# A hybrid decoder layer on eight cores: memory projections moved into tile 0's xBC stage, x rows ahead of the casts, a final norm row by row

## The chip, the cores and the metric

The kernel runs on all 8 cores of one Trainium2 chip. Each core takes one prompt (2048 tokens) and 16 of the 128 sample tokens; the cores share nothing but the memory. The metric is the device time in microseconds of the slowest core.

## What is computed

One layer of a hybrid decoder and a final norm. The reference, cut to what matters here:

```
mem_n = rmsnorm(mem_prompt, norm_mem_w)                 # 256 rows x 1024
mk = mem_n @ w_mem_k                                     # 256 x 1024, an output too
mv = mem_n @ w_mem_v                                     # 256 x 1024, an output too
x += mixer(rmsnorm(x, norm_mix_w), mk, mv)               # conv branch, SSD branch, attention into mk/mv
x += (silu(n @ w_gate) * (n @ w_up)) @ w_down            # n = rmsnorm(x, norm_ffn_w)
y = rmsnorm(x, norm_final_w)                             # prompt rows and sample rows
```

The mixer projects the normed rows into dt, xBC (24 blocks of 128 columns, each followed by a causal convolution of width 4), z, q, the conv branch and gates. Keys and values of the memory (mk, mv) are first read by the attention, after the xBC stage.

## The kernel before

The 2048 tokens are worked through in four tiles of 512 (NT = 4). One list, ORDER, made by program_order() and tile_order(t), holds named steps; each engine walks through the same list and executes its part of each step, so ORDER fixes the order on every engine, and semaphores tie the engines together.

Ahead of tile 0 stand the memory steps: the norm of two blocks of 128 memory rows (norm_rows: nsq is Square with a sum on ScalarE, nvr the Ln and Exp that make the factor, nxm the multiply on VectorE; norm_turn: nxn the transposes on TensorE, nev the copy to SBUF), then mk (cbk, mc), mkT (the keys transposed, four blocks) and mv, each on a weight slab of 1024 x 512. The norms of x rows ("mix") and of the sample's rows ("smix") stand between. The transposed rows are in G1, both for the memory and for the prompt.

A tile begins with dt, then 24 blocks xb (c) of the xBC projection: 8 matmuls of 512 columns, ScalarE copies to a buffer, VectorE makes four diagonals dg, TensorE runs the convolution cv (c - 1), ScalarE applies Silu, TensorE transposes xT (c - 2). In tile 0 the sample's tokens use the same weights (s_xb, s_dt).

Weights come as slabs of up to 1 MB (bf16) into three slots, WR[0] to WR[2], in the order LOADS. In tile 0 they are cast from f32 by DMAs that GpSimd issues (line 1890, queue q0); every second one is also stored back as bf16 (wsc, line 2035) and read from there later. The load of slab i + 2 stands at the first step of slab i and waits until slab i - 1, which had its slot, is used up, so loads run at most two slabs ahead. SP issues all plain loads and stores (queue q1, line 2009 for the loads) in program order: at the start constants, memory rows, norm weights, four x rows, the sample's row. GpSimd issues two casts and the dtw load at once, and a third cast as soon as the constants are converted. dgA, 24 diagonals for the conv branch, is built by VectorE after the last mv.

At the end, "dn" adds the down projection to X, and final_norm(t) squares all rows (fsq), makes all factors at once (fvr) and multiplies (fin) into two buffers ostg, from which SP stores. In the last tile the sample's rows are the fifth, j = 4, their down projection comes after the prompt's.

Of the kernel before, what the change touches and what calls it, by code (L numbers as in the profile page):

```python
# [12 lines left out]
D = 1024  # L13
# [59 lines left out]
LOADS = [("mem", k) for k in MEM_SLABS] + [(t, k) for t in range(NT) for k in (LATER_SLABS if t else TILE_SLABS)]  # L73
# [163 lines left out]
def tile_order(t):  # L237
    o = [("dt", t)]
    for c in range(24):
        o.append(("xb", t, c))  # L240
        if t == 0 and c % 4 == 3:
            o.append(("s_xb", c // 4))
        if t == 0 and 4 <= c < 9:
            o.append(("s_dt", c - 3))
# [75 lines left out]

def final_norm(t):
    return [("fsq", t, j) for j in range(4 + (t == NT - 1))] + [("fvr", t)] + [("fin", t, j) for j in range(4 + (t == NT - 1))]


def program_order():
    o = norm_rows("mem", 0, range(2)) + norm_turn("mem", 0, range(2)) + norm_rows("smix", 0, (0,)) + norm_rows("mix", 0, range(3))
    for cbk in range(2):
        o += [("mk", cbk, mc) for mc in range(2)] + [("mkT", cbk, b) for b in range(4)]
        if cbk == 0:
            o += norm_turn("smix", 0, (0,)) + norm_rows("mix", 0, (3,))  # L330
    o += [("mv", cbk, mc) for cbk in range(2) for mc in range(2)]
# [12 lines left out]
NRM_USES = [("mem", 0), ("mix", 0)] + [(k, t + (k == "mix")) for t in range(NT) for k in ("ffn", "mix", "fin") if (k, t) != ("mix", NT - 1)]  # L344
# [80 lines left out]
def build():  # L425
# [266 lines left out]
    def pe_program(eng):  # L692
# [48 lines left out]
        for at_step[0], step in enumerate(ORDER):  # L741
            kind = step[0]
            if kind == "nxn":
# [4 lines left out]
                bank = take((6, 7) if late else R8, ("n", nid), (ev, nid // 2 + 1))  # L748
# [5 lines left out]
            elif kind in ("mk", "mv"):  # L754
# [4 lines left out]
                bank = take(R8, step, (S("mem_cp"), n + 1))  # L759
                for k in range(8):  # L760
                    ins = pe.eng.matmul(bank[:, :], G1[:, k, mc * 128:(mc + 1) * 128], w3[:, k, :], start=k == 0, stop=k == 7)
# [3 lines left out]
            elif kind == "mkT":  # L765
# [3 lines left out]
                bank = take(R8, step, (S("KT"), n + 1))  # L769
                proj512(bank, w3, bb * 128, 0, 256).then_inc(S("mkT_mm"), 1)  # L770
# [235 lines left out]
            elif kind == "dn":  # L1006
# [3 lines left out]
                for q, (k0, kn) in enumerate(DSPLIT):  # L1010
                    w3 = slab(t, ("d", cbk, q))[:, 0:kn * 512].rearrange("p (k c) -> p k c", k=kn)
                    for j in range(4):
# [4 lines left out]
                    if t == NT - 1:  # L1017
# [152 lines left out]
    def act_program(eng):  # L1170
# [17 lines left out]
        for step in ORDER:  # L1188
            kind = step[0]
            if kind == "nsq":  # L1190
# [3 lines left out]
                src = {"mix": Xn[:, j, :], "smix": xs0, "sffn": xs1}.get(which, X[:, j, :])  # L1194
# [20 lines left out]
            elif kind == "nev":  # L1215
# [6 lines left out]
                if step[1][0] == "s":  # L1222
                    copy(SG1[:], fap(pT[:, 0:1], [[128, 8], [1, NSB]])).then_inc(S("g1a"), 1)
                else:
                    copy(G1[:, :, j * 128:(j + 1) * 128], pT[:, 0:1024].rearrange("p (k t) -> p k t", k=8)).then_inc(S("g1a"), 1)
# [192 lines left out]
            elif kind == "fvr":  # L1418
                t = step[1]
                act.after_step()  # L1420
                rstd(fst[:, 5:10], fst[:, 0:5], D).then_inc(S("frs"), 1)
# [62 lines left out]
    def dve_program(eng):  # L1484
# [23 lines left out]

        h8 = "p (h q) -> p h q"
# [15 lines left out]
        for step in ORDER:  # L1525
            kind = step[0]
            if kind == "nxm":
# [3 lines left out]
                src = {"mix": Xn[:, j, :], "smix": xs0, "sffn": xs1}.get(which, X[:, j, :])  # L1531
# [4 lines left out]
            elif kind == "nev":  # L1536
# [8 lines left out]
                else:  # L1545
                    dve.eng.tensor_copy(G1[:, :, j * 128:(j + 1) * 128], pT[:, 0:1024].rearrange("p (k t) -> p k t", k=8)).then_inc(S("g1d"), 1)
# [4 lines left out]
            elif kind == "mv":  # L1551
# [19 lines left out]
            elif kind == "xb":  # L1571
# [6 lines left out]
                diag(dg[n % 2], cw[:, c, :], 4).then_inc(S("dg"), 1)  # L1578
                dve.wait_ge(S("dg"), n + 1)
# [170 lines left out]
            elif kind == "dn":  # L1750
                _, t, cbk = step
                for j in range(4):
                    dve.wait_ge(S("dn_mm"), t * 8 + cbk * 4 + j + 1)
                    xj = X[:, j, cbk * 512:(cbk + 1) * 512]
                    tt(xj, xj, BANK[("dn", t, cbk, j)][:, :], ALU.add).then_inc(S("dn"), 1)
                if t == NT - 1:
                    dve.wait_ge(S("s_slab"), V_SLAB[(t, ("d", cbk, 2))])
                    xj = xs1[:, cbk * 512:(cbk + 1) * 512]
                    milestone(tt(xj, xj, BANK[("s_d", cbk)][0:NSB, :], ALU.add))
# [117 lines left out]
    def pool_program(eng):  # L1877
# [127 lines left out]
    def sp_program(eng):  # L2005
# [51 lines left out]
        for step in ORDER:  # L2057
# [7 lines left out]
            if kind == "gate" and step[2:] == (1, 2):  # L2065
# [3 lines left out]
                sp.wait_ge(S("nxm"), NORM_NO[("mix", t, 3)] + 1)  # L2069
# [200 lines left out]
```

## Time and profile before

| | |
|---|---|
| median of 3 runs | 2047.09 us (2045.72 to 2049.63) |
| the profiled execution | 2037.04 us |
| its span, slowest core | 2035.4 us (cores 2014.9 to 2035.4) |
| TensorE matmul busy | 1846.8 us, 91% |
| VectorE, ScalarE, GpSimd busy | 985.6, 898.7, 429.6 us |
| chain that ended last | PE 72%, DMA 13%, DVE 6% |

In the rows, PE is TensorE's matmuls, PEld its weight loads, DVE VectorE, ACT ScalarE, POOL GpSimd, SPq the queue of SP; ps is a PSUM bank. The time in brackets is how long the engine had been idle and what ended that. Times count from the start of the span. PEclk is the granted share of TensorE's clock.

### The profile page before, as it was taken

Reading aid. Unit: us, or ns where it says so; the run is one execution under the profiler, and the core shown is the slowest. Engines: PE = TensorE matmul, PEld = TensorE weight load, DVE = VectorE, ACT = ScalarE, POOL = GpSimd, SP = SyncE. Lnnn points to the kernel's source line nnn. Section 1 sums busy time; section 2 is a strip of 40 time slices with the busy share of each in tenths; the row PEclk is TensorE's granted clock in tenths of the full one; section 3 lists DMA queues with packets and bytes.
Section 4 is the critical chain, followed back from the end, with each engine's and each line's share of the span. In section 5 each row is a group of like instructions: output and inputs, shape, how many; then the busy total and the mean of one; then the engine's idle time right before and its main releaser. Section 6 shows DMA issues by size and latency. Waiting matters only on the chain.

```text
span 2035.4 us, 36974 instructions; the slowest of 8 cores (2014.9 to 2035.4 us)
## 1 busy us (share of the span) xinstructions
PE 1846.8 (91%) x12042; PEld 933.3 (46%) x12258; DVE 985.6 (48%) x2208; ACT 898.7 (44%) x2034; POOL 429.6 (21%) x570
## 2 busy tenths in 40 slices
PE   3898999878889999988999999998999999998997
PEld 1454554334344554434444454444444445554642
DVE  3437787132134687524425488724424468733212
ACT  3455764123235666403517576513425567532211
POOL 0002443000000344202320144302321063310000
PEclk9998999989999999999999999999999999999998
DMA  9856777999889787888975455577985333265553
GB/s 202 166 117 117 148 157 146 199 212 195 182 199 215 190 198 167 208 223 215 266 207 175 117 158 145 146 205 197 256 221 206 120 110 111 88 187 136 133 122 98
DMA packets 63178, 348.97 MB, mean 171 GB/s; under 512 B 7136, under 2 KB 8800, under 8 KB 36864
## 3 DMA queue, kind: packets, MB, share of 16 engines
q0 software_dynamic: 27968, 161.30, 43.4%
q1 hardware_dynamic: 35024, 185.29, 26.1%
q8 instruction: 105, 1.72, 0.3%
q14 instruction: 81, 0.66, 0.1%
HBM read 405.18 MB, written 69.56 MB: 233 GB/s over the span
## 4 chain that ended last, share of the span: by engine, by line
PE 72%; DMA 13%; DVE 6%; issue 5%; ACT 4%; DVEq 0%; POOL 0%; SPq 0%; ACTq 0%; POOLq 0%
PE ps L725 34%; DMA WR<-wpk 8%; PE ps L1014 7%; PE ps L953 5%; PE ps L815 4%; PE ps L970 4%; PE ps L797 3%; DMA wsc<-WR 2%; DMA G<-x_sample 2%; PE ps L730 2%; PE ps L980 1%; PE ps L842 1%; PE ps L840 1%; PE ps L893 1%; PE ps L807 1%
## 5 line engine op out<-in xcount | busy, mean ns | idle before, releaser
L725 PE MATMUL ps<-G,WR 128*128 128x512 bf16 (+1 forms) x4104 | 921.6, 373 | 45.1 <-DMA WR<-wpk 31.1
L725 PEld LDWEIGHTS ps<-G,WR 128*128 128x128 bf16 x4224 | 403.8, 99 | 451.3 <-issue 71.5
L1890 POOL DMA_DIRECT2D WR<-wpk x115 | 63.8, 555 | 856.8 <-PE ps L730 267.6
L1494 DVE SCALAR_TENSOR_TENSOR sA<-sA,ps 128x512 f32<-128x512 f32 x96 | 65.9, 687 | 241.1 <-PE ps L970 148.2
L1488 DVE TENSOR_TENSOR HB<-sA,ps 128x512 bf16<-128x512 f32 x88 | 60.2, 688 | 235.3 <-PE ps L725 167.6
L1299 ACT ACTIVATE Ltt<-ps,nbi 128x128 bf16<-128x128 f32 x512 | 146.1, 375 | 61.2 <-PE ps L842 60.7
L1014 PE MATMUL ps<-WR,HB 128*128 128x512 bf16 x688 | 155.3, 383 | 9.9 <-DMA WR<-wpk 6.1
L1408 ACT ACTIVATE sA<-ps 128x512 f32<-128x512 f32 x88 | 52.1, 596 | 172.8 <-PE ps L725 172.6
L953 PE MATMUL ps<-G,WR 128*128 128x512 bf16 x502 | 119.3, 379 | 5.9 <-DVE G L1719 4.6
L815 PE MATMUL ps<-WR,G 128*128 128x512 bf16 x495 | 118.2, 386 | 1.1 <-issue 0.2
L970 PE MATMUL ps<-YN,WR 128*128 128x512 bf16 x502 | 117.3, 384 | 0.7 <-issue 0.2
L1014 PEld LDWEIGHTS ps<-WR,HB 128*128 128x128 bf16 x704 | 68.5, 99 | 94.5 <-issue 16.2
L797 PE MATMUL ps<-xb,dg 128*128 128x512 bf16 x366 | 97.5, 384 | 3.0 <-DVE dg L1491 1.3
L1174 ACT ACTIVATE G<-ps 128x512 bf16<-128x512 f32 (+2 forms) x69 | 47.7, 711 | 114.5 <-PE ps L752 81.7
L1488 DVE TENSOR_TENSOR X<-X,ps 128x512 f32<-128x512 f32 x32 | 22.0, 688 | 149.4 <-PE ps L1014 149.4
L1581 DVE COPY histB<-xb 128x3 bf16<-128x3 bf16 x96 | 19.7, 205 | 137.3 <-ACT xb L1174 135.2
L1923 POOL TENSOR_TENSOR xddt<-HB,dsd 128x512 bf16<-128x512 bf16 x64 | 67.5, 1054 | 82.3 <-DVE Btok L1591 73.7
L1394 ACT ACTIVATE sA<-ps 128x512 f32<-128x512 f32 x64 | 38.2, 597 | 105.3 <-PE ps L725 76.7
L1174 ACT ACTIVATE xb<-ps 128x512 bf16<-128x512 f32 x96 | 57.6, 600 | 60.3 <-PE ps L725 60.1
L1488 DVE TENSOR_TENSOR MCt<-Ltt,MCt 128x512 bf16<-128x512 bf16 x128 | 77.0, 601 | 7.9 <-ACT Ltt L1299 7.8
L1939 POOL TENSOR_TENSOR gst<-gst,eps 128x1 f32<-128x1 f32 x64 | 13.5, 211 | 316.1 <-ACT ynbt L1313 316.1
L970 PEld LDWEIGHTS ps<-YN,WR 128*128 128x128 bf16 x512 | 51.0, 100 | 63.4 <-issue 5.2
(253 smaller groups left out, 2734.0 us busy)
## 6 DMA issues: line engine op xcount, KB each, us to landing
WR<-wpk POOLq DMA_DIRECT2D x73, 1024.0 KB, 11.5
WR<-wsc SPq DMA_DIRECT2D x71, 1024.0 KB, 6.3
wsc<-WR SPq DMA_DIRECT2D x27, 1024.0 KB, 10.1
WR<-wpk POOLq DMA_DIRECT2D x32, 768.0 KB, 9.7
WR<-wsc SPq DMA_DIRECT2D x32, 768.0 KB, 5.2
G<-st_ssmT POOLq DMA_DIRECT2D x12, 1024.0 KB, 12.1
sssmT<-G POOLq DMA_DIRECT2D x12, 1024.0 KB, 9.2
wsc<-WR SPq DMA_DIRECT2D x12, 768.0 KB, 7.8
```

The lines of the kernel that those rows point to most:

```text
L725: ins = pe.eng.matmul(bank[:, t0:t0 + cn], w3[:, k, c0:c0 + 128], G1[:, k, t0:t0 + cn], start=k == 0, stop=k == 7)
L797: ins = pe.eng.matmul(bank[:, :], dg[n % 2][:, k, :], xb[n % 2][:, k:k + T], start=k == 0, stop=k == 3)
L815: ins = pe.eng.matmul(bank[:, :], G1[:, k, j * 128:(j + 1) * 128], w3[:, k, :], start=k == 0, stop=k == 7)
L953: ins = pe.eng.matmul(bank[:, :], w3[:, k, :], src[:, k, :], start=k == 0, stop=k == 7)
L970: ins = pe.eng.matmul(bank[:, :], w3[:, k, :], YN[:, k, :], start=k == 0, stop=k == 15)
L1014: ins = pe.eng.matmul(banks[j][:, :], hT_v[:, k0 + k, j * 128:(j + 1) * 128], w3[:, k, :], start=k0 + k == 0, stop=k0 + k == 21)
L1174: return act.eng.activation(out=out, in_=in_, func=AF.Copy, scale=scale)
L1299: ins = act.eng.activation(out=Lt[n % 3][:, hh, :], in_=BANK[step][:, hh * 128:(hh + 1) * 128], func=AF.Exp, bias=nbi[:, h0 + hh:h0 + hh + 1])
L1488: return dve.eng.tensor_tensor(out=out, in0=in0, in1=in1, op=op)
L1494: return dve.eng.scalar_tensor_tensor(out=out, in0=in0, scalar=scalar, in1=in1, op0=op0, op1=op1)
L1890: eng.dma_start(out=WR[i % NSLOT][:, 0:n], in_=src).then_inc(loaded(i)[0], 16)
L1923: eng.tensor_tensor(out=xdd[n % 2].rearrange(h8, h=8), in0=xs_v[:, j, g * 512:(g + 1) * 512].rearrange(h8, h=8), in1=fap(dsd4[:, j, g * 8: ...
```

## The change

It has three parts.

The memory work moves. Its norm stands at block 5 of tile 0's xBC stage (transposes at block 6), mk and mkT after blocks 7 and 11, mv after blocks 15 and 19. LOADS puts each of the four memory slabs behind the xBC slab before it. The memory rows now land in Xn after x rows 0 and 1 are read, their transposed form goes to G2, and the banks are taken from the seven that tile 0 uses. The sample's norm is transposed at block 2. dgA is built three diagonals at a time in blocks 8 to 15.

The start is ordered anew. SP loads x row 0, norm weights, x rows 1 to 3, the sample's row, and then, once rows 0 and 1 are multiplied, the memory rows. GpSimd issues the dtw load and one cast, waits for x row 3, then issues the other casts.

The last final norm goes row by row: the sample's down projection of the last third stands ahead of the prompt's, and for j in 4, 0, 1, 2, 3 come its add (dna), Square, factor and, with a delay, the multiply, in place in X, from where it is stored.

```
 def tile_order(t):
@@
+        if t == 0 and c == 2:
+            o += norm_turn("smix", 0, (0,))
+        if t == 0 and c == 6:
+            o += norm_turn("mem", 0, range(2))
         if t == 0 and c % 4 == 3:
             o.append(("s_xb", c // 4))
+            if c in (7, 11):
+                o += [("mk", c // 4 - 1, mc) for mc in range(2)] + [("mkT", c // 4 - 1, b) for b in range(4)]
+            elif c in (15, 19):
+                o += [("mv", c // 4 - 3, mc) for mc in range(2)]
@@
         if c == 5:
             o.append(("acs2", t))
+            if t == 0:
+                o += norm_rows("mem", 0, range(2))
@@
+LAST = (4, 0, 1, 2, 3)
 def final_norm(t):
+    if t == NT - 1:
+        o = []
+        for j in LAST:
+            o += [("dna", t, j), ("fsq", t, j), ("fvr", t, j)] + [("fin", t, LAST[LAST.index(j) - 1])] * (0 <= j < 2)
+        return o + [("fin", t, j) for j in (1, 2, 3)]
@@ def program_order():
-    o = norm_rows("mem", 0, range(2)) + norm_turn("mem", 0, range(2)) + norm_rows("smix", 0, (0,)) + norm_rows("mix", 0, range(3))
...
+    o = norm_rows("mix", 0, range(4)) + norm_turn("mix", 0, range(4)) + norm_rows("smix", 0, (0,))
@@ LOADS
+for _n, _k in enumerate((("mk", 0), ("mk", 1), ("mv", 0), ("mv", 1))):
+    LOADS.insert(2 + 2 * _n, ("mem", _k))
@@ VectorE, xb
+                if t == 0 and 8 <= c < 16:
+                    diag(dgA[:, c - 8], scw[:, c - 8, :], 3)
@@ GpSimd, start
-        for i in range(NSLOT - 1):
-            cast_load(i)
...
+        cast_load(0)
+        pool.wait_ge(S("xn_ld3"), 16)
+        for i in range(1, NSLOT - 1):
+            cast_load(i)
@@ SP, start
-        for j in range(2):
-            load(X[:, j, :], memin[j * 128:(j + 1) * 128, :], "x_ld%d" % j)
+        load_xn(0, 0)
         load_nrm(0)
-        for j in range(4):
+        for j in range(1, 4):
             load_xn(0, j)
         load(xs0, xs_in, "xs_ld")
-        next_nrm("mem", 0, "nxm", 2)
+        sp.wait_ge(S("nxm"), 2)
+        for j in range(2):
+            load(Xn[:, j, :], memin[j * 128:(j + 1) * 128, :], "x_ld%d" % j)
+        next_nrm("mix", 0, "nxm", NORM_NO[("smix", 0, 0)] + 1)
@@ TensorE, dn
+                    early = t == NT - 1 and cbk == 1 and q == 2
+                    if early:
+                        for k in range(kn):
+                            last = pe.eng.matmul(BANK[("s_d", cbk)][0:NSB, :], hTs[:, k0 + k, :], w3[:, k, :], start=k0 + k == 0, stop=k0 + k == 21)
+                        s_slab(last, t, ("d", cbk, q))
```

TensorE, xBC blocks 6 to 8 of tile 0 (L725 a block's projection, L797 the convolution, L807 the transposes, L730 the sample's part), before:

```order
30 L797 MATMUL ps<-xb,dg 128x512 x4
31 L807 MATMUL ps<-cstb,sCt 128x128 x4
32 L725 MATMUL ps<-G,WR 128x512 x8
33 L797 MATMUL ps<-xb,dg 128x512 x4
34 L807 MATMUL ps<-cstb,sCt 128x128 x4
35 L725 MATMUL ps<-G,WR 128x512 x8
36 L730 MATMUL ps<-SG,WR 128x16 x32
37 L797 MATMUL ps<-xb,dg 128x512 x4
38 L807 MATMUL ps<-cstb,sCt 128x128 x4
```

and now (L739, L813, L823, L744; L766 are norm transposes, L775 and L785 the projections mk and mkT):

```order
25 L739 MATMUL ps<-G,WR 128x512 x8
26 L766 MATMUL ps<-cstb,Ltt 128x128 x8
27 L766 MATMUL ps<-cstb,xddt 128x128 x8
28 L813 MATMUL ps<-xb,dg 128x512 x4
29 L823 MATMUL ps<-cstb,sCt 128x128 x4
30 L739 MATMUL ps<-G,WR 128x512 x8
31 L744 MATMUL ps<-SG,WR 128x16 x32
32 L775 MATMUL ps<-WR,G 128x512 x16
33 L785 MATMUL ps<-G,WR 128x256 x32
34 L813 MATMUL ps<-xb,dg 128x512 x4
```

Behind block 6 stand now 16 transposes of the memory rows, and behind the sample's part of block 7 the 48 matmuls of mk and mkT.

ScalarE, block 5 of the same stage, before (L1424 and L1426 the sample's dt, L1283 and L1285 the decays, L1262 Silu, L1174 a copy):

```order
42 L1174 ACTIVATE xb<-ps 128x512
43 L1424 ACTIVATE X<-X 16x32
44 L1426 ACTIVATE X<-X 16x32
45 L1283 ACTIVATE eac<-acs 128x256
46 L1285 ACTIVATE dsd<-dsd 128x128
47 L1262 ACTIVATE sCt<-ps,cons 128x512
48 L1174 ACTIVATE xb<-ps 128x512
```

and now (L1227 Square of a memory row, L1199 and L1201 its factor):

```order
32 L1195 ACTIVATE xb<-ps 128x512
33 L1450 ACTIVATE X<-X 16x32
34 L1452 ACTIVATE X<-X 16x32
35 L1304 ACTIVATE eac<-acs 128x256
36 L1306 ACTIVATE dsd<-dsd 128x128
37 L1227 ACTIVATE yb,nst<-YN 128x1024
38 L1199 ACTIVATE nst<-nst,epsc 128x1
39 L1201 ACTIVATE nst<-nst 128x1
40 L1227 ACTIVATE yb,nst<-YN 128x1024
41 L1199 ACTIVATE nst<-nst,epsc 128x1
42 L1201 ACTIVATE nst<-nst 128x1
43 L1283 ACTIVATE sCt<-ps,cons 128x512
44 L1195 ACTIVATE xb<-ps 128x512
```

Six instructions stand now between the decays and the next Silu.

VectorE, the end of the program, before (L1488 adds the down projection, L1494 the final multiply):

```order
1620 L1488 TENSOR_TENSOR X<-X,ps 128x512 x4
1621 L1488 TENSOR_TENSOR YN<-YN,ps 16x512
1622 L1488 TENSOR_TENSOR X<-X,ps 128x512 x4
1623 L1488 TENSOR_TENSOR YN<-YN,ps 16x512
1624 L1494 SCALAR_TENSOR_TENSOR ostg<-X,fst,MCt 128x1024 x4
1625 L1494 SCALAR_TENSOR_TENSOR YN<-YN,fst,MCt 16x1024
```

and now (L1514 and L1520):

```order
1628 L1514 TENSOR_TENSOR X<-X,ps 128x512 x4
1629 L1514 TENSOR_TENSOR YN<-YN,ps 16x512 x2
1630 L1514 TENSOR_TENSOR X<-X,ps 128x512
1631 L1520 SCALAR_TENSOR_TENSOR YN<-YN,fst,MCt 16x1024
1632 L1514 TENSOR_TENSOR X<-X,ps 128x512
1633 L1520 SCALAR_TENSOR_TENSOR X<-X,fst,MCt 128x1024
1634 L1514 TENSOR_TENSOR X<-X,ps 128x512 x2
1635 L1520 SCALAR_TENSOR_TENSOR X<-X,fst,MCt 128x1024 x3
```

The sample's add moved ahead of the second four, and the multiplies stand between and behind the adds.

## Rows read from the trace of the kernel before

**Rows 1.** Timeline: start us, us, engine, line, operation, out<-in, count, [idle before <-releaser].

```profile
3.39 2.88 SPq L2009 DMA_DIRECT2D YN<-x_prompt  x4
...
28.41 1.28 DVE L1494 SCALAR_TENSOR_TENSOR Ltt<-X,nst,MCt 128x1024 bf16<-128x1024 f32 x1
...
31.79 4.96 PE L761 MATMUL ps<-WR,G 128*128 128x512 bf16 x16 [0.94 <-DVE G L1546]
...
41.21 1.04 ACT L1206 ACTIVATE yb<-YN 128x1024 bf16<-128x1024 f32 x1
...
43.13 1.28 DVE L1494 SCALAR_TENSOR_TENSOR sCt<-YN,nst,MCt 128x1024 bf16<-128x1024 f32 x1 [0.45 <-ACT nst L1180]
...
44.85 1.28 DVE L1494 SCALAR_TENSOR_TENSOR ynbt<-YN,nst,MCt 128x1024 bf16<-128x1024 f32 x1 [0.44 <-ACT nst L1180]
...
62.28 3.98 DVE L1491 TENSOR_SCALAR dgA<-cstb,cons 128x128 bf16<-128x128 bf16 x24
...
67.81 1.01 PE L780 MATMUL ps<-dtw,G 128*128 128x32 bf16 x32 [4.97 <-DVE G L1546]
```

**Rows 2.** DMA issues, 0 to 180 us: transfers, KB each, median us from issue to landing.

```profile
YN<-x_prompt SPq DMA_DIRECT2D x4, 512.0 KB, 32.1
```

**Rows 3.** DMA queues: packets, MB, engine share; first 10 to 20, then 36 to 40 us.

```profile
q0 software_dynamic: 178, 1.33, 78.8%
q1 hardware_dynamic: 177, 0.66, 22.0%
...
q1 hardware_dynamic: 459, 1.37, 95.7%
```

**Rows 4.** Cast loads (line 1890) issued in 0:5, 7:8, 61:63 and 113:115 us: landing.

```profile
DMA to landing us min/median/max: 13.3/17.2/21.1
...
DMA to landing us min/median/max: 27.2/27.2/27.2
...
DMA to landing us min/median/max: 18.7/18.7/18.7
...
DMA to landing us min/median/max: 10.6/10.6/10.6
```

**Rows 5.** Windows: stretch, busy us (count) per engine, PEclk, DMA share, GB/s.

```profile
68.00:95.80 27.80, 25.20 (x213) 12.86 (x214) 11.19 (x63) 16.25 (x28) 0.53 (x1) 0.93 0.84 201
95.80:113.30 17.50, 17.38 (x128) 10.34 (x129) 4.60 (x26) 8.82 (x14) 0.53 (x1) 0.90 0.39 63
113.30:125.40 12.10, 12.05 (x97) 6.42 (x97) 4.53 (x26) 6.05 (x10) 0.53 (x1) 1.00 0.58 110
```

**Rows 6.** Chain of work that ended last: start us, us, what; one xBC block.

```profile
113.90 1.73 PE ps L725 x8
```

**Rows 7.** Timeline, blocks 5 to 9 of the xBC stage of tile 0.

```profile
90.22 1.28 ACT L1262 ACT_TABLE_LOAD   x1
...
92.35 0.38 PE L807 MATMUL ps<-cstb,sCt 128*128 128x128 bf16 x4 [1.58 <-ACT sCt L1262]
...
102.79 3.58 PE L725 MATMUL ps<-G,WR 128*128 128x512 bf16 x8
```

**Rows 8.** Windows, columns as in rows 5: the later part of tile 0.

```profile
360.00:590.00 230.00, 191.55 (x918) 89.70 (x933) 51.84 (x70) 49.55 (x82) 14.31 (x27) 0.95 0.95 201
```

**Rows 9.** Timeline, the last 16 us.

```profile
2019.19 1.68 PE L1022 MATMUL ps<-WR,YN 128*16 128x512 bf16 x7
...
2021.80 1.05 ACT L1417 ACTIVATE yb<-YN 16x1024 bf16<-16x1024 f32 x1 [0.44 <-DVE YN L1488]
...
2025.10 2.48 DVE L1494 SCALAR_TENSOR_TENSOR ostg<-X,fst,MCt 128x1024 f32<-128x1024 f32 x2 [3.44 <-ACT fst L1180]
...
2032.93 0.33 SPq L2093 DMA_DIRECT2D y_sample<-YN  x1
```

**Rows 10.** Stores of y_prompt (line 2096) in the tail: landing.

```profile
DMA to landing us min/median/max: 2.6/2.6/2.7
```

More of the change, by code:

```diff
@@ L747, in pe_program @@
                 late = step[1] == "ffn" and step[3] >= 2
-                bank = take((6, 7) if late else R8, ("n", nid), (ev, nid // 2 + 1))
+                bank = take((6, 7) if late else R7 if step[1] in ("smix", "mem") else R8, ("n", nid), (ev, nid // 2 + 1))
                 pT = bank[:].bitcast(BF16)
@@ L758, in pe_program @@
                 wait_g1("mem", 0)
-                bank = take(R8, step, (S("mem_cp"), n + 1))
+                bank = take(R7, step, (S("mem_cp"), n + 1))
                 for k in range(8):
-                    ins = pe.eng.matmul(bank[:, :], G1[:, k, mc * 128:(mc + 1) * 128], w3[:, k, :], start=k == 0, stop=k == 7)
+                    ins = pe.eng.matmul(bank[:, :], G2[:, k, mc * 128:(mc + 1) * 128], w3[:, k, :], start=k == 0, stop=k == 7)
                 ins.then_inc(S("mem_mm"), 1)
@@ L768, in pe_program @@
                 w3 = slab("mem", ("mk", cbk))[:].rearrange("p (k c) -> p k c", k=8)
-                bank = take(R8, step, (S("KT"), n + 1))
-                proj512(bank, w3, bb * 128, 0, 256).then_inc(S("mkT_mm"), 1)
+                bank = take(R7, step, (S("KT"), n + 1))
+                for k in range(8):
+                    ins = pe.eng.matmul(bank[:, 0:256], w3[:, k, bb * 128:(bb + 1) * 128], G2[:, k, 0:256], start=k == 0, stop=k == 7)
+                ins.then_inc(S("mkT_mm"), 1)
                 if bb == 3:
@@ L1016, in pe_program @@
                             ins.then_inc(S("dn_mm"), 1)
-                    if t == NT - 1:
+                    if t == NT - 1 and not early:
                         if q == 0:
@@ L1224, in act_program @@
                 else:
-                    copy(G1[:, :, j * 128:(j + 1) * 128], pT[:, 0:1024].rearrange("p (k t) -> p k t", k=8)).then_inc(S("g1a"), 1)
+                    copy((G2 if step[1] == "mem" else G1)[:, :, j * 128:(j + 1) * 128], pT[:, 0:1024].rearrange("p (k t) -> p k t", k=8)).then_inc(S("g1a"), 1)
             elif kind in ("mk", "mv"):
@@ L1420, in act_program @@
                 act.after_step()
[L1421 removed]
+                if t == NT - 1:
+                    j = step[2]
+                    P = 128 if j < 4 else NSB
+                    rstd(fst[0:P, 5 + j:6 + j], fst[0:P, j:j + 1], D).then_inc(S("frs"), 1)
+                else:
+                    rstd(fst[:, 5:10], fst[:, 0:5], D).then_inc(S("frs"), 1)
             elif kind == "s_dt" and step[1] == 2:
@@ L1751, in dve_program @@
                 _, t, cbk = step
-                for j in range(4):
[L1753 to L1759, printed above, removed]
+                if (t, cbk) != (NT - 1, 1):
+                    for j in range(4):
+                        add_down(t, cbk, j)
+                if t == NT - 1 and cbk == 0:
+                    add_sample_down(cbk)
+            elif kind == "dna":
+                _, t, j = step
+                if j == 4:
+                    add_sample_down(1)
+                else:
+                    add_down(t, 1, j)
             elif kind == "fin":
```

41 lines of the change are left out of this document (21 added, 20 removed).

## The prediction

> **What bounds the kernel now.** I read the profile in this order. First the timeline of the first 70 us. TensorE gets its first useful projection at 31.8 us, and the first instruction of tile 0, the dt projection, starts only at 67.81 us [rows 1]. Up to there the core has waited for rows to land, then worked through the memory projections with gaps, and at the end stood 5.0 us while VectorE built 24 dgA diagonals [rows 1]. Second the DMA views, to see why rows land late: the four x rows were issued at 3.4 us and landed about 32 us later [rows 2], although the plain queue alone moved 1.37 MB in 4 us (343 GB/s); beside weight casts it moved 0.66 MB in 10 us, packet for packet with the casts (177 against 178) [rows 3]. So the start is bound by what stands beside the rows in the DMA engines. Third the stage into which the projections move: in the steady part of tile 0's xBC stage TensorE is busy 12.05 of 12.10 us per slab, and the DMA engines 0.58 [rows 5]. That stage is bound by TensorE, with DMA time to spare. Later in tile 0 it is the reverse: over 360 to 590 us DMA is 0.95 busy and TensorE idles 38 of 230 us [rows 8]. Slabs are loaded at most two ahead, so a start that comes earlier moves that stretch too, and is not swallowed by it. Last the tail: TensorE ends at 2020.87 us (2019.19 + 1.68) and the span at 2035.4, 14.5 us of a serial chain [rows 9].
>
> **Part 1, start of tile 0.** Before x row 3, the plain queue now holds constants (0.40 MB), x0, the norm weights and x1 to x3 (2.6 MB), 3.0 MB in all, and one cast instead of three. The first cast issued at 1.5 us landed 13.3 us later [rows 4], now about 0.6 us later for the dtw load ahead of it, so at 15.4. Beside it the plain queue gets 0.066 MB/us, enough for constants and x0, 0.92 MB, by about 14.5. The other 2.1 MB go at 0.343 MB/us, 6.1 us, plus about 0.8 us to the semaphore: x3 lands at 21.4. From landing to the next projection: Square to VectorE's multiply 1.9 us (41.21 to 43.13), multiply to first projection 3.4 us (28.41 to 31.79, through transposes and the copy to G) [rows 1]. So dt starts at 21.4 + 5.3 = 26.7, against 67.8: **41.1 us earlier**. The sample's row, 64 KB behind x3, no longer waits 33 us but lands just after; its multiply and the four copies run beside TensorE. Bounds: x3 as early as 18 (rows and cast share without loss), as late as 26 (all of it at the mixed rate until 20 us).
>
> **Part 2, the memory work on TensorE, now inside the xBC stage.** 64 matmuls of 512 columns at 1.73 us per 8 [rows 6] are 13.8 us; 64 of 256 columns are half of that, 6.9; 24 transposes of 128 columns a quarter each, 1.3. Together **22.0 us** on the path, since nothing there is idle to hide it. The stage resumes each time from ready operands, because ScalarE (6.0 of 12.1 us busy) and VectorE (4.5) have slack [rows 5]. In that slack lie the eight copies on ScalarE, the KT and Vb casts, and the dgA diagonals, 0.5 us for each of blocks 8 to 15; the 4 us that those cost alone are gone with the old start. If the slack were gone the diagonals would cost 4 us again.
>
> **Part 3, the norm of the memory rows at block 5.** ScalarE is here already the bound: between two table loads it does the dt exponentials, the load back to Silu starts at 90.22, and TensorE waits 1.58 us for the Silu output, until 92.35 [rows 7]. Two memory rows are put between, 1.72 us each (the step from 43.13 to 44.85 [rows 1]): **3.4 us** more. Behind them wait Silu 4, the xb copy 6, VectorE's multiplies with a drain and dg diagonals behind those, and on TensorE the memory transposes, which now stand ahead of conv 5 and stop it too. The pause grows from 1.6 to about 5 us. A pause has a second price here: after a stretch of waits and of small fp32 matmuls TensorE ran eight 512-column matmuls in 3.58 us, half speed (1.2 GHz), instead of 1.73 [rows 7]. I take that once, **1.7 us**, between 0 and 3.4 (twice that long). "TensorE: Matmul & The Clock Gate" of the Trainium skill, section on HAM oscillation, says that gaps put into a running matmul loop throttle it anew each time, a rule that speaks against placing work behind a stalled norm; the slow row agrees that a restart can cost this. With the page's rule the 1.7 us stay in the sum; without it the time would be 1.7 us lower.
>
> **Part 4, casts in the stage.** Ten slabs instead of six pass, with one to three others in flight. A cast alone lands 10.6 us after issue; the third of three close ones 18.7 [rows 4]. A slot comes free two steps before the need. For xb2, mk1, xb3 and mv0 these are 19 to 26 us (6.9 for mk plus 12.1, 17.5 or more [rows 5]); for xb4, mv1 and xb5 15.5 (12.1 + 3.45), and in each 15.5 us two casts, a store and pmv outputs must pass. In busy time: 0.58 of 12.1 us is 7.0 for one cast and, half the time, a store of 1 MB (1.5 on average at 343 GB/s), so a cast is 5.5. Two are 11, store and outputs 3, about 14 of 15.5 us, near the 0.95 at which the later stretch loses 38 of 230 us [rows 8]. I take **2 us** in all, bounds 0 and 8 (three times 18.7 - 15.5, rounded down, or up with a store each). Up to here: 41.1 - 22.0 - 3.4 - 1.7 - 2 = **12.0 us** gained.
>
> **Part 5, the tail.** Before: TensorE's end 2020.87, sample add, Square at 2021.80, table load, first multiply 2025.10, an ostg buffer awaited, last multiply and store 2032.93, end 2035.4 [rows 9]. Now the sample's 7 matmuls come before the last 28, so its Square starts near 2015.7 and, by the old 3.15 us with the table load, its norm factor is ready at 2018.85. Then ScalarE needs 1.72 us per row; but VectorE works in order: the sample's multiply (1.3) holds up row 1's add, and row 0's multiply row 2's. Followed through: row 0's factor 2020.6, row 1's 2022.7, row 2's 2024.7, row 3's 2026.5; row 3's multiply ends 2027.8, its store lands 2.6 us later [rows 10] at 2030.5, and the span ends 0.6 after, 2031.1: **4.2 us** gained. Bounds 3 (stores queue up) and 6.5 (only row 3's own chain). The in-place multiply frees ostg, so the old 1.6 us buffer wait [rows 9] is gone without a new one.
>
> **Sum.** 12.0 + 4.2 = 16.2 us. The profiled execution took 2037.04 us (span 2035.4), 10 us under the median of the runs shown, 2047.09; I subtract from the median: 2030.9, say **2031 us**; a profiled run would show near 2021.
>
> **Rivals.**
> A, the forecast: the stage stays TensorE-bound but for the block-5 pause. For it: DMA only 0.58 busy there. 2026 to 2036, chance 0.60.
> B, better: no clock drop, no cast late, x3 at 18, tail 6.5: 16.2 + 1.7 + 2 + 3.4 + 2.3 = 25.6, time 2021.5. Against it: it needs all at once; half is likelier. 2021 to 2026, chance 0.17.
> C, the casts become the bound in blocks 12 to 23: 8 us or more of waits on WR, and x3 at 26 besides: 16.2 - 6 - 4.6 = 5.6, time 2041. Chance 0.14, 2036 to 2043. "DMA: Bandwidth & Descriptors" of the Trainium skill, section "Issuing engines are not separate DMA queues", says that loads from all issuing engines share the same 16 DMA engines. By that rule the casts held back at the start are not saved but come due later, which is this rival's mechanism; in the trace q0 and q1 do share the time [rows 3].
> D, nothing: x3 lands as late as now, 37 us, because the plain queue is slow at start for another reason than the casts. Then dt starts at 42.5, 25.3 - 29.1 = -3.8, and with the tail 0.4: 2046.7. Chance 0.05. Against it: 343 GB/s at 36 to 40 us.
> E, slower: each cast in the stage lands as the one issued at 7.4 us did, 27.2 us after issue [rows 4], since memory rows, history loads, stores and two casts are in flight. Each of xb4, mv1 and xb5 is then 27.2 - 15.5 = 11.7 us late, 35 us for 2: 2047.1 - 16.2 + 33 = 2064. It decides from a landing time of 15.5 + 18.2 / 3 = 21.6 us on. Chance 0.04.
>
> **How the numbers follow.** 2031 is A's. Eight in ten: A, B's and most of C's share, 2022 to 2040, which also holds the bounds of x3's landing and of the waits. Some 0.2%, 4.1 us, is what a measurement of this kernel can tell from no change. Faster by more: A, B and nearly all of C, 0.90; same: D and C's end, 0.06; slower: E, 0.04.
>
> **What would show it.** In the new profile: x3's Square near 21.5 us, dt's matmuls at 26 to 28; every slab released in blocks 16 to 23 about 12 us earlier than now; a TensorE idle of about 5 us at block 5 put down to the memory rows' multiply; waits on WR under 3 us before block 24; last store's issue about 7 us after TensorE's end. Wrong would be: dt after 35, more than 8 us of waits on WR in the stage, other idle at the eight memory steps, or a first 360-to-590 stretch that grew by what the start saved.

## Result, and the profile after

The changed kernel was timed twice, each time beside the kernel before. The ratio of its time to the kernel before was 0.9889 [0.9839, 0.9938] the first time and 0.992 [0.9906, 0.9934] the second (label e9_changed_again below). On 2047.09 us the second, the narrower, is 2030.7 us; the first is 2024.4. The profiled execution took 2030.3 us, span 2028.7, on core 1. Some executions were disturbed on one die and are left out; where the profiled one was (e4, e6, e7), its marks and rows below come from cores 4 to 7, on the other die.

The start, core 1 of the changed kernel. Timeline: start us, us, engine, line, operation, out<-in, count, [idle before <-releaser].

```profile
2.22 0.54 POOL L1931 DMA_DIRECT2D WR<-wpk  x1
2.44 0.43 SPq L2052 DMA_DIRECT2D MCt<-nrm_bc  x1
...
9.30 1.06 ACT L1227 ACTIVATE yb<-YN 128x1024 bf16<-128x1024 f32 x1 [1.62 <-DMA YN<-x_prompt]
...
19.41 1.28 DVE L1520 SCALAR_TENSOR_TENSOR ynbt<-YN,nst,MCt 128x1024 bf16<-128x1024 f32 x1 [11.18 <-DMA MCt<-nrm_bc]
20.40 1.06 ACT L1227 ACTIVATE yb<-YN 128x1024 bf16<-128x1024 f32 x1 [9.27 <-DMA YN<-x_prompt]
...
23.57 1.08 POOL L1931 DMA_DIRECT2D WR<-wpk  x2 [20.81 <-DMA YN<-x_prompt]
...
25.77 1.28 DVE L1520 SCALAR_TENSOR_TENSOR sCt<-YN,nst,MCt 128x1024 bf16<-128x1024 f32 x1 [0.44 <-ACT nst L1201]
...
29.31 1.01 PE L796 MATMUL ps<-dtw,G 128*128 128x32 bf16 x32 [1.09 <-DVE G L1582]
```

Row x0 lands at 9.2 us and its norm factor is ready by 11.2. Its multiply waits until 19.3, because the norm weights, the next on the plain queue, land only there. Row x1 lands at 20.4. The fourth row opens Pool's gate at 23.57. The dt projection stands at 29.31, where it stood at 67.81 [rows 1].

The pause at block 5, TensorE of the same execution:

```profile
55.30 0.61 PE L766 MATMUL ps<-cstb,Ltt 128*128 128x128 bf16 x8 [3.57 <-DVE Ltt L1520]
57.02 1.01 PE L766 MATMUL ps<-cstb,xddt 128*128 128x128 bf16 x8 [1.11 <-DVE xddt L1520]
57.83 1.91 PE L813 MATMUL ps<-xb,dg 128*128 128x512 bf16 x4
...
69.51 1.03 PE L813 MATMUL ps<-xb,dg 128*128 128x512 bf16 x4
```

TensorE waits 3.57 and 1.11 us for the normalized memory rows, then runs one convolution at half speed, 1.91 us where the next of its kind takes 1.03.

ScalarE in the same place shows what it waits for:

```profile
49.69 1.28 ACT L1450 ACT_TABLE_LOAD   x1
...
51.94 1.04 ACT L1227 ACTIVATE yb<-YN 128x1024 bf16<-128x1024 f32 x1
...
53.66 1.04 ACT L1227 ACTIVATE yb<-YN 128x1024 bf16<-128x1024 f32 x1
...
55.50 1.28 ACT L1283 ACT_TABLE_LOAD   x1
56.79 0.69 ACT L1283 ACTIVATE sCt<-ps,cons 128x512 bf16<-128x512 f32 x1
```

The two memory rows stand, without a gap, between dt's exponentials and the load back to Silu. This is the place of the 90.22 load in [rows 7], 3.4 us longer.

What Pool waited for before its last casts in the stage (timeline of POOL), and the DMA issues of the first 150 us (transfers, KB each, median us to landing):

```profile
94.71 0.53 POOL L1931 DMA_DIRECT2D WR<-wpk  x1 [6.43 <-PE ps L785]
112.40 1.05 POOL L1931 DMA_DIRECT2D WR<-wpk  x2 [17.17 <-DMA wsc<-WR]
122.28 0.53 POOL L1931 DMA_DIRECT2D WR<-wpk  x1 [8.82 <-PE ps L744]
```

```profile
WR<-wpk POOLq DMA_DIRECT2D x13, 1024.0 KB, 13.6
wsc<-WR SPq DMA_DIRECT2D x4, 1024.0 KB, 18.9
YN<-x_prompt SPq DMA_DIRECT2D x4, 512.0 KB, 17.9
MCt<-nrm_bc SPq DMA_DIRECT2D x2, 512.0 KB, 16.4
```

Rows x0 to x3 land 17.9 us after issue in the median, instead of 32.1 [rows 2]. At 112.4 a slot is freed late, a wait the prediction did not have. Its slab (xb3) landed at 82.1, but SP, which issues in order, came to the store of it only at 91.9, behind the outputs of mk, and the store took 20.0 us. TensorE had finished with the slab at 106.2, so the store cost this cast 5.7 us; the rest of Pool's 17.17 us of idle time is the usual wait for TensorE. Even so TensorE waited only 1.05 and 0.53 us for slabs in this stage on this core.

The tail:

```profile
2012.46 6.22 PE L1035 MATMUL ps<-WR,HB 128*128 128x512 bf16 x28
...
2013.40 1.06 ACT L1438 ACTIVATE yb<-YN 16x1024 bf16<-16x1024 f32 x1 [43.30 <-DVE YN L1514]
...
2014.62 1.28 ACT L1199 ACT_TABLE_LOAD   x1
...
2022.32 1.04 ACT L1438 ACTIVATE yb<-X 128x1024 bf16<-128x1024 f32 x1
...
2024.23 1.28 DVE L1520 SCALAR_TENSOR_TENSOR X<-X,fst,MCt 128x1024 f32<-128x1024 f32 x1 [0.43 <-ACT fst L1201]
```

TensorE ends at 2018.68, the last multiply at 2025.51, the span at 2028.7: 10.0 us of tail against 14.5 before [rows 9]. The sample's Square and the table load now lie under TensorE's last 28 matmuls.

**Where the time went.** One total of 2030 us says little: from the third mark below to TensorE's end the median core took 1649.5 us in the first profile of the changed kernel and 1640.5 in the second. So I read marks on each core and take their median: dt's first matmul; the end of tile 0's xBC stage (VectorE's copy of the last block's history); VectorE's first addition in the mixer's last projection (`HB<-sA,PTt`); TensorE's end and the span's end. "Scan" is end of stage to that addition, "tail" is TensorE's end to the span's end. The expectations quoted below call the third mark the first FFN. It is not: VectorE's first FFN multiply comes some 89 us later. The gain is the sum of what end of stage, scan and tail save against the kernel before.

```
kernel                     dt    stage end   scan   tail   gain   ratio to before, timed
before                    64.9     146.8    224.7   14.6    -
the change                28.8     136.4    219.5   10.0   20.2   0.9889 [0.9839, 0.9938]
e9_changed_again          27.7     136.2    219.5   10.0   20.4   0.992  [0.9906, 0.9934]
e1_tail_only              66.1     147.0    224.5   10.0    4.6   1.001  [0.996, 1.006]
e2_start_only             28.4     136.1    219.9   14.5   15.6   0.992  [0.9903, 0.9937]
e3_no_gate                40.3     148.5    220.1   10.0    7.5   0.9953 [0.9912, 0.9995]
e4_all_behind_x3          21.3     135.4    219.5   10.0   21.2   0.9901 [0.9885, 0.9917]
e5_turn_at_7              27.7     139.0    220.1   10.0   17.0   0.9898 [0.9844, 0.9952]
e6_before_banks_by_5      65.4     146.4    220.5   14.6    4.6   0.9948 [0.9912, 0.9985]
e7_after_banks_back       28.3     137.7    223.8   10.0   14.6   0.9939 [0.9899, 0.9979]
e8_memory_behind_cast     21.3     132.8    219.8   10.0   23.5   0.9888 [0.9846, 0.9931]
e10_memory_behind_first   21.7     132.9    219.6   10.0   23.6   0.9902 [0.9887, 0.9916]
e11_memory_behind_second  21.7     132.6    219.5   10.0   24.0   0.9921 [0.9905, 0.9938]
```

A gain of 20.2 us is 0.990 of 2047.09. It has three parts: start and stage 10.4, scan 5.2, tail 4.6. Medians of different columns can come from different cores and need not add up: the scan of the kernel before is 222.8 to 223.0 us on three cores and 224.7 to 224.8 on five. Means over the eight cores do add up, and are the better sum: 9.8, 4.2 and 4.6, together 18.6 us, and 10.2, 4.3 and 4.6, together 19.1, for e9. The scan's part is not in the forecast at all. The timed ratios agree with the marks to about 0.004 but cannot rank variants that differ by 4 us or less. The marks can, for the stretches that they cover; the one time that a kernel was profiled again unchanged (e9), they returned within 1.1 us.

### The profile page after: what moved, and what is told of

The parts are those of the page before. It is cut to its first block, busy times and chain, and to the rows that moved or that the text cites. A ratio compares the mean times of both kernels' runs of the same rounds, so it can differ in the third digit from the quotient of the medians.

```text
span 2028.7 us, 37209 instructions; the slowest of 8 cores (2000.6 to 2028.7 us)
## 1 busy us (share of the span) xinstructions
PE 1864.9 (92%) x12258; PEld 933.5 (46%) x12258; DVE 985.1 (49%) x2208; ACT 901.7 (44%) x2042; POOL 429.8 (21%) x570
## 4 chain that ended last, share of the span: by engine, by line
PE 70%; DMA 15%; DVE 5%; issue 5%; ACT 4%; POOL 0%; DVEq 0%; ACTq 0%; SPq 0%; POOLq 0%
PE ps L739 35%; DMA WR<-wpk 10%; PE ps L1035 5%; PE ps L969 5%; PE ps L831 4%; PE ps L986 4%; DMA wsc<-WR 3%; PE ps L813 3%; PE ps L744 1%; PE ps L858 1%; PE ps L856 1%; PE ps L996 1%; PE ps L909 1%; ACT yb L1227 1%; DMA YN<-x_prompt 1%
## 5 line engine op out<-in xcount | busy, mean ns | idle before, releaser
L739 PE MATMUL ps<-G,WR 128*128 128x512 bf16 (+1 forms) x4160 | 938.4, 376 | 44.2 <-DMA WR<-wpk 35.8
L739 PEld LDWEIGHTS ps<-G,WR 128*128 128x128 bf16 x4160 | 398.4, 99 | 461.1 <-issue 84.7
L1520 DVE SCALAR_TENSOR_TENSOR sA<-sA,ps 128x512 f32<-128x512 f32 x96 | 66.0, 687 | 238.8 <-PE ps L986 148.8
L1514 DVE TENSOR_TENSOR HB<-sA,ps 128x512 bf16<-128x512 f32 x88 | 60.1, 687 | 246.1 <-PE ps L739 186.5
L1429 ACT ACTIVATE sA<-ps 128x512 f32<-128x512 f32 x88 | 52.1, 597 | 184.9 <-PE ps L739 184.7
L1035 PEld LDWEIGHTS ps<-WR,HB 128*128 128x128 bf16 x704 | 68.6, 99 | 97.2 <-issue 19.1
L813 PE MATMUL ps<-xb,dg 128*128 128x512 bf16 x384 | 99.5, 382 | 2.1 <-DVE dg L1517 1.3
L1514 DVE TENSOR_TENSOR X<-X,ps 128x512 f32<-128x512 f32 x32 | 21.9, 686 | 133.5 <-PE ps L1035 133.5
L1415 ACT ACTIVATE sA<-ps 128x512 f32<-128x512 f32 x64 | 38.2, 597 | 103.0 <-PE ps L739 82.5
L1422 ACT ACTIVATE sA<-ps 128x512 f32<-128x512 f32 x32 | 19.1, 597 | 137.1 <-PE ps L739 137.1
L1982 POOL TENSOR_TENSOR gst<-gst,eps 128x1 f32<-128x1 f32 x64 | 13.5, 211 | 312.2 <-ACT ynbt L1334 312.2
```

What stands on the lines that cost most here:

```text
L739: ins = pe.eng.matmul(bank[:, t0:t0 + cn], w3[:, k, c0:c0 + 128], G1[:, k, t0:t0 + cn], start=k == 0, stop=k == 7)
L813: ins = pe.eng.matmul(bank[:, :], dg[n % 2][:, k, :], xb[n % 2][:, k:k + T], start=k == 0, stop=k == 3)
L1035: ins = pe.eng.matmul(banks[j][:, :], hT_v[:, k0 + k, j * 128:(j + 1) * 128], w3[:, k, :], start=k0 + k == 0, stop=k0 + k == 21)
L1514: return dve.eng.tensor_tensor(out=out, in0=in0, in1=in1, op=op)
L1520: return dve.eng.scalar_tensor_tensor(out=out, in0=in0, scalar=scalar, in1=in1, op0=op0, op1=op1)
```

## The experiments

**e1: the tail alone.** The kernel before with the last final norm row by row, samples first.

```diff
+        for j in LAST:
+            o += [("dna", t, j), ("fsq", t, j), ("fvr", t, j)] + ...
```

> The kernel before with the row-by-row final norm alone. My theory: the two parts of the change add up and do not touch each other. The tail from TensorE's last matmul to the end of the span was 14.5 us and is 10.0 us in the changed kernel; this kernel should show 10.0 us too, and 4.5 us less in all (ratio 0.9978), with dt of tile 0 still starting at 67.8 us. Rival: the shorter tail is worth nothing, since the slowest core is slow for other reasons: ratio 1.000.

The tail is 10.0 us on every core (10.0 to 10.1) against 14.5 to 14.6, and dt, stage and scan are within 1.3 us of what they were. The timed ratio, 1.001 [0.996, 1.006], is too wide for 4.6 us (0.9978) to be told from zero. The gain is shown by the marks, not by the total.

**e2: the start alone.** The changed kernel with the old tail.

```diff
-        for j in LAST:
-            o += [("dna", t, j), ("fsq", t, j), ("fvr", t, j)] + ...
+    return [("fsq", t, j) for j in range(4 + (t == NT - 1))] + ...
```

> The changed kernel with the old final norm. My theory: the stage's end comes 9.9 us earlier than before (as in the changed kernel's profile) and that is kept to the end: ratio 0.995, tail 14.5 us. Rival: what the start gains is partly swallowed by the stretch of tile 0 in which the casts are the bound (360 to 590 us); then the end is 5 us earlier or less (0.9975 or more). A second rival, that the start is worth more than the profile of one core shows, gives 0.991 or less.

dt 28.4, stage end 136.1, scan 219.9, tail 14.5: all but the tail is there, and the ratio is 0.992 [0.9903, 0.9937]. Start and tail add up. The expected 0.995 lies outside this interval; 0.991, the rival of a start worth more, lies in it. And the scan, which no line of the start part seems to touch, is 4.8 us shorter. That opened the question that e6 and e7 settle.

**e3: no gate for the casts.** The changed kernel, its memory work in the stage and its plain loads in the new order, but all three casts issued at the start.

```diff
         cast_load(0)
-        pool.wait_ge(S("xn_ld3"), 16)
         for i in range(1, NSLOT - 1):
```

> The changed kernel, but GpSimd does not wait for x row 3: dtw and three casts go out at once, as before. My theory: the rows' late landing came from the casts beside them. Three casts of 1.05 MB at 0.133 MB/us keep the plain queue at 0.066 MB/us to about 27 us, so x3 lands at about 30 and dt starts at 36 instead of 29.3; the slabs come earlier, which gains nothing. About 6.5 us later than the changed kernel. Rival: the order of the plain loads alone did it and the wait is idle: dt at 29 to 30, no difference.

Its DVE timeline (core 2) shows the rows coming in one by one beside the casts:

```profile
18.73 1.28 DVE L1520 SCALAR_TENSOR_TENSOR ynbt<-YN,nst,MCt 128x1024 bf16<-128x1024 f32 x1 [10.51 <-DMA MCt<-nrm_bc]
27.98 1.28 DVE L1520 SCALAR_TENSOR_TENSOR Ltt<-YN,nst,MCt 128x1024 bf16<-128x1024 f32 x1 [7.96 <-ACT nst L1201]
35.45 1.28 DVE L1520 SCALAR_TENSOR_TENSOR xddt<-YN,nst,MCt 128x1024 bf16<-128x1024 f32 x1 [6.18 <-ACT nst L1201]
```

dt comes at 40.3 and the stage ends at 148.5, 1.7 us later than in the kernel before. Moving the memory work gains nothing at the start by itself; the gate is worth 12 us, where 6.5 were expected. That is rival D's arithmetic (dt at 42.5, a loss of 3.8), though D named another reason than the casts. The gate for two casts is all that differs from the changed kernel, and with it dt comes at 28.8. So the casts were the reason.

**e4: every cast behind x3.** The opposite edit: not even the first cast goes before the rows.

```diff
-        cast_load(0)
         pool.wait_ge(S("xn_ld3"), 16)
-        for i in range(1, NSLOT - 1):
+        for i in range(NSLOT - 1):
```

> The changed kernel, but the first cast, too, waits for x row 3. My theory: with the plain queue alone 3.0 MB go at 0.343 MB/us and x3 lands at 12 to 13 us, dt could start at 18, and the first projection then waits for its slab, issued at 13 and landing 11 to 13 us later, at 24 to 26 instead of 30.2: 4 to 6 us faster than the changed kernel. Rival: the plain queue is slow at the start by itself (in the changed kernel x row 0 was in at 9.2 us, the norm weights, the next on the queue, only at 19.3): x3 no earlier than 20, and the first projection waits for a cast until 33 or later, 3 us slower.

dt comes at 21.3, 7.5 us earlier than with the change, yet the stage ends at 135.4, hardly before the same four cores of the changed kernel (135.7, in e9 136.5). Of the expected 4 to 6 us at most 1 came, and the rival's 3 us loss did not. TensorE now waits for the first slab, core 7:

```profile
28.27 5.12 PE L739 MATMUL ps<-G,WR 128*128 128x512 bf16 x16 [5.05 <-DMA WR<-wpk]
```

Over the cores this wait is 3.9 to 5.9 us. dt is not the mark that counts; the first projection behind it is, and it needs all rows and a slab. "DMA: Bandwidth & Descriptors" of the Trainium skill, section "Issuing engines are not separate DMA queues", says that transfers started by different engines run on the same 16 DMA engines and interleave. The trace agrees: the rows come earlier, and the first slab lands at 28.1 us (core 7), where it landed at 19.0 in the changed kernel (core 1).

**e5: the memory transposes one block later.**

```diff
-        if t == 0 and c == 6:
+        if t == 0 and c == 7:
             o += norm_turn("mem", 0, range(2))
```

> The changed kernel with one step moved: the transposes of the normalized memory rows stand behind block 6 of the first xBC stage instead of behind block 5. If the 3.57 + 1.11 us of idle TensorE at block 5 come from the wait for the norm of the memory rows alone, one more block of projection and convolution (some 5 us) stands in front, the waits before and after the transposes fall together below 2 us, and the end of the stage comes 2 to 4 us earlier than in the changed kernel (136.4 in the median of the cores, so 132 to 135), the whole 0.1 to 0.2% faster than it. If the DVE is behind anyway (its queue, not the place of the transposes, is what is late), the idle time moves with the step and the stage ends at 136 as before.

Both my cases missed. The waits for Ltt and xddt are gone, but the pause is not shorter (TensorE, core 4):

```profile
52.32 1.03 PE L813 MATMUL ps<-xb,dg 128*128 128x512 bf16 x4
58.37 0.58 PE L823 MATMUL ps<-cstb,sCt 128*128 128x128 bf16 x4 [5.02 <-ACT sCt L1283]
58.75 3.31 PE L739 MATMUL ps<-G,WR 128*128 128x512 bf16 x8
```

One convolution runs first, then TensorE stands 5.02 us for Silu's output, which is queued on ScalarE behind the same two Squares and the table load. Afterwards eight projection matmuls run at half speed, 3.31 us instead of 1.89. The stage ends at 139.0, 2.6 us later. Cores 0, 2 and 6 show the same 5.0 us. So the pause is ScalarE's, not the place of the transposes. In the change the 16 transposes partly fill a pause that exists anyway.

**e6 and e7: only the PSUM banks.** Tile 0 takes its banks in rotation from seven. The moved memory work and the samples' transposes make 19 more takes from that rotation (2 + 1 transposes, 4 mk, 8 mkT, 4 mv), so from the scan on every user has a bank 5 further (19 modulo 7). e6 gives the kernel before that shift; e7 takes it from the changed kernel.

```diff
     R6 = tuple(range(6))
+    RPOS[R7] = 5
```

```diff
     R6 = tuple(range(6))
+    RPOS[R7] = 2
```

> The kernel before, with nothing changed but where the rotation over seven PSUM banks starts: at bank 5 instead of bank 0, which is the shift that the 19 added takes of the moved memory work leave (19 modulo 7). Theory: the 3.5 us that the changed kernel gains between the end of the first xBC stage and the first tile's FFN come from this shift. Then here dt (64.9) and the end of the stage (146.8) stay within 1 us, the single wait of 7.1 us of the sample's state matmuls for the DVE breaks into waits of under 2 us, and the FFN starts 3 to 4 us earlier than in the kernel before (370.6, so about 367), ratio 0.998. Rival: the gain comes from the order of memory and sample work (the samples' norm rows and the diagonals are elsewhere); then the 7.1 us stay and the FFN starts at 370 to 371.

> The changed kernel with its rotation over seven PSUM banks started at bank 2, so that from the scan on each take falls on the bank that it has in the kernel before (19 + 2 is a multiple of 7). Theory of the banks: the end of the stage stays at 136 to 137, the wait of 7 us for the DVE is back in the scan, and the first FFN starts 3 to 4 us later than in the changed kernel (356.6, so about 360), ratio to before 0.990 to 0.991 instead of 0.989. Rival, that the order of the work did it: no such wait, FFN at 356 to 357.

Waits of TensorE in 151 to 200 us, and in 141 to 190 for e7, whose stage ends 10 us earlier (line waited at, releaser: us in total, times, longest us). The kernel before:

```profile
PE ps L840 <- DVE PTt L1488: 7.1, 1, 7.1
PE ps L831 <- ACT CT L1262: 1.0, 1, 1.0
```

e6, the same program shifted (core 5):

```profile
PE ps L816 <- DVE PTt L1489: 3.1, 2, 1.6
PE ps L832 <- ACT CT L1263: 1.0, 1, 1.0
```

The changed kernel:

```profile
PE ps L831 <- DVE PTt L1514: 3.1, 2, 1.6
PE ps L1085 <- DVE HB L1520: 0.4, 1, 0.4
```

e7, the changed kernel shifted back (core 5):

```profile
PE ps L857 <- DVE PTt L1515: 7.1, 1, 7.1
PE ps L1086 <- DVE HB L1521: 0.4, 1, 0.4
```

The wait of 7.1 us stands on all eight cores of the kernel before. It comes and goes with the rotation alone, in both directions, and with it 4.2 us of scan in e6 (224.7 to 220.5) and 4.3 in e7 (219.5 to 223.8); by means it is 3.6 and 3.8. That is less than 7.1, as several shorter waits, together about 3 to 4 us, stand in its place. The timed ratios lie on the expected side, 0.9948 [0.9912, 0.9985] for e6. One initial value is worth about as much as the whole rewrite of the tail. The windows of this stretch show the clock as well (us, busy us of PE, PEld, DVE, ACT, POOL, PEclk, DMA share, GB/s), first the kernel before, then e6 (core 5), then the changed kernel:

```profile
151.00:200.00 49.00, 40.50 (x340) 22.00 (x346) 33.02 (x57) 24.80 (x57) 11.83 (x14) 0.90 0.66 118
```

```profile
151.00:200.00 49.00, 43.76 (x373) 23.65 (x374) 37.00 (x67) 27.76 (x65) 13.44 (x18) 1.00 0.65 126
```

```profile
141.00:190.00 49.00, 44.28 (x365) 23.45 (x366) 36.39 (x66) 27.03 (x63) 13.04 (x17) 0.97 0.75 166
```

With the 7.1 us wait the granted clock over the stretch is 0.90 to 0.93 (all cores before, cores 4 to 7 of e7), without it 0.97 to 1.00 (all cores of the change, cores 4 to 7 of e6).

**e8 and e10: the memory rows behind the first slab.** e4 with one wait more: SyncE loads the two memory rows only when the first cast has landed. e10 is the same kernel again, beside the changed one on one chip.

```diff
         sp.wait_ge(S("nxm"), 2)
+        sp.wait_ge(*loaded(0))
         for j in range(2):
             load(Xn[:, j, :], memin[j * 128:(j + 1) * 128, :], "x_ld%d" % j)
```

> The changed kernel with all three first casts behind the fourth x row, and the two memory rows' loads behind the landing of the first cast. With all casts behind the x rows alone, dt stood at 21.1 us and the first projection waited some 5 us for its slab, with the casts landing 11.7, 20.2 and 27.4 us after issue. If the memory rows (1 MB on the other queue at the same time) are what makes them late, the first cast lands 10 to 11 us after issue, the third 24 us, the waits for slabs fall by 1 to 3 us and the stage ends at 134 to 136. If the casts by themselves are the limit (three of them in some 24 to 27 us whatever else runs), the stage ends at 136 to 137 again, as it did with dt at 29 and at 21 us.

> The kernel that has all first casts behind the fourth x row and the memory rows behind the first cast's landing, again, beside the changed kernel. Its first profile had dt at 21.3, the end of the stage at 132.8 and the first FFN at 352.8, some 4 us before the changed kernel. If that is the edit's and not one execution's, the same marks return within 1 us and the ratio to before is 0.002 to 0.004 under the changed kernel's: 0.986 to 0.988. If it was chance, the marks stand at 136 and 356.

Landing of the three casts (line 1931), min/median/max over the three. e4, core 7:

```profile
DMA to landing us min/median/max: 11.7/20.2/27.4
```

e10, core 3, and its waits for slabs and for the memory rows:

```profile
DMA to landing us min/median/max: 11.1/17.1/24.8
```

```profile
PE ps L739 <- DMA WR<-wpk: 4.3, 1, 4.3
PE ps L766 <- DVE Ltt L1520: 3.6, 1, 3.6
```

The first cast lands 7.8 to 11.3 us after issue on the cores of e10 (9.8 to 12.7 in e4) and the wait for it falls to 1.6 to 4.5 us. The stage ends at 132.8 and 132.9 in the two executions, 3.3 us before the changed kernel's 136.2 beside it. e4's stage ends at 135.4, and on the same four cores e8's and e10's at 132.8 and 133.1: holding back the memory rows is worth 2.3 to 2.6 us, and the stage ends before the 134 to 136 expected of e8. By the marks this is, with e11, the best version. By its timed ratio, 0.9902 [0.9887, 0.9916], it is faster than the kernel before, but it misses the 0.986 to 0.988 expected of e10, and the interval overlaps that of the changed kernel on the same chip, 0.992 [0.9906, 0.9934]. That it beats the changed kernel is thus shown by the marks alone.

**e9: the changed kernel again**, unedited, beside e10 and e11.

> The changed kernel once more, on the same chip as the two that follow, so that they can be compared with it. Its first timing had an interval of half a per cent to each side. Expected ratio to before 0.989 to 0.991, end of the first xBC stage at 136 to 137, first FFN at 356 to 357.

All marks return within 1.1 us; the ratio, 0.992, is the narrower of the two quoted above and just over the 0.989 to 0.991 expected.

**e11: the memory rows behind the second slab.**

```diff
-        sp.wait_ge(*loaded(0))
+        sp.wait_ge(*loaded(1))
```

> As the one above, but the memory rows behind the second cast's landing (some 8 us later). Two theories of what the memory rows' loads cost: if they slow only the casts beside them, the slabs land another 1 to 2 us earlier, but the memory rows themselves land at 44 to 48 us, and the wait for their norm behind block 5 (3.6 + 0.7 us) grows by 2 to 6 us, so the stage ends 1 to 4 us later than above, at 134 to 137. If the rows are in time all the same, the stage ends at 132 or earlier.

The memory rows are issued at 29 to 35 us instead of 23 to 29, and hardly anything moves: the wait for Ltt is the same 3.6 us, the stage ends at 132.6 (132 or earlier was expected if the rows are in time). The rows are in time all the same, so the pause at block 5 is not a wait for their landing. With e5 this points to ScalarE's order of work as its cause, which is argued here and not shown by a run of its own. Its timed ratio, 0.9921 [0.9905, 0.9938], is above e10's though its marks are equal; the difference lies behind the third mark, or is chance, and I leave it open. A version without the pause, with the memory rows' Squares elsewhere on ScalarE, was not tried.

## Point by point

**What bounds the start** held. Without casts beside the rows dt comes early (e4: 21.3), with three beside them late (e3: 40.3), and the change, with one, lies between.

**Part 1** (dt 26.7, 41.1 us earlier) was right in mechanism and 2.1 to 2.6 us off in size. The cast landed after 16.8 us, not 13.3, and beside it the norm weights came at 19.3; the mixed rate went on longer than I let it. Pool's gate, which opens on x3, fell at 23.57 instead of 21.4. Part of the 41.1 was in my choice of core: dt of the kernel before stands at 67.81 on the profiled core but at 64.9 in the median, so the shift is 38.5 us on the profiled cores and 36.1 in the median (37.2 in the mean).

**Parts 2 to 4** (22.0 + 3.4 + 1.7 + 2 = 29.1 us added to the stage) were somewhat too dear. From dt to the end of the stage a core took 81.1 us before and 108.5 after, in the mean: 27.4 us added (27.9 in e9). The memory work has its forecast size (mk and mkT start 3.45 us apart, 62.57 and 66.02, as two times 1.73). The pause is 3.57 + 1.11 = 4.7 us against about 5. The clock costs 0.9 us on the convolution and some tenths on the transposes, under the 1.7 taken. The waits for slabs, forecast at 2, are 0 to 1.7 us on seven cores and 2.6 on one. Together these take off about 2 us, which is the difference. "TensorE: Matmul & The Clock Gate" of the Trainium skill, section on HAM oscillation, calls gaps in a matmul loop a cause of repeated throttling; the trace agrees at block 5, where the granted clock is 0.50 from 57.8 to 59.7 us and the convolution takes 1.91 us instead of 1.03, and in the scan, with 0.90 against 0.97.

Up to here the forecast was 12.0 us and the means give 9.8: two errors in opposite directions, 3.9 us less shift and 1.7 less cost. The small difference between forecast and mark is in part luck.

**The step that failed** is the one that carries the earlier start on to the end: the forecast has no term for tile 0's scan, takes the later stretches as only moved, and takes the changed banks as free. The 7.1 us wait stood in the trace of before, at line 840, and the change of its banks stood in the diff (R8 to R7 at three places). The working prices every instruction that moved, and no PSUM bank. The term that it lacks is 4.2 us in the mean (5.2 in medians), about as much as the tail's.

**Part 5** (4.2 us) was right nearly row by row: row 3's norm factor came 5.4 us after TensorE's end (forecast 5.6 after the 2020.87 it reckoned from), the last multiply's end 6.8 (forecast 6.9), the span's end 10.0 (forecast 10.2). Gained: 4.6.

**Sum.** Forecast 16.2, marks 18.6 to 20.2, timed 16.4 [13.5, 19.2] and 22.7 [12.7, 33.0] us of 2047.09. That 2031 us is so close is partly luck: a missing gain of 4 to 5 us stands against a start that was forecast about 2 us too high, and the later stages spread by more than both. A profiled execution near 2021 us was forecast too; the first took 2030.3, the second 2018.75.

**The rivals.** C and E did not come: ten slabs pass with at most 2.6 us of waits where E had 35. The rule behind C, that held-back casts come due later, is right, as e4 shows (3.9 to 5.9 us of waits for 7.5 us of earlier dt), but in the change itself it costs almost nothing. D is excluded by e3 against the change. B's time, 2021.5, is near the first timing, 2024.4, but three of its four conditions failed: the clock dropped, x3 landed at 23.6 and the tail gave 4.6.

## What to carry to other kernels

Where a start is bound by transfers, take the first heavy operation as the mark, not the first small one, and order the queue by what that operation needs: all rows and one slab, and nothing else in flight until both are there. When steps are moved between pools that rotate, work out the shift (added takes modulo pool size) and look for every long wait downstream that hangs on it; an offset of one number can be tried by itself. Judge small gains by marks over all cores, since the total of 2 ms spreads by more than they bring, and add up means, not medians.

## What was not expected of the hardware

- A cast and plain loads in flight together: the cast took 16.8 us (1 MB written) where one alone took 10.6 [rows 4], and 0.5 MB norm weights issued at 2.44 us landed at 19.3. "DMA: Bandwidth & Descriptors" of the Trainium skill, section "Queues, rings and completion order", says that each DMA engine goes round its queues packet by packet; the counts in [rows 3], 178 against 177, agree.
- A store of a 1 MB slab took 18.9 us in the median in this stage. One, issued 9.8 us after its slab had landed, held the slot 5.7 us longer than TensorE did.
- A long wait of TensorE can hang on one initial value of a bank rotation: one wait of 7.1 us, or several of at most 1.8 us, in otherwise equal programs.
